# Conditioning pieces of a hybrid trunk layer: a fourfold row fold with one product, one unit later

### What is the reference?

```python
cond = jax.nn.silu(c)                                       # (1, 1024)
mod = (cond @ w_ada[l] + b_ada[l]).reshape(b_, N_SUB, 3, d)  # w_ada: 1024 x 9216
h = modulate(rms_norm(x, norm_gains[l, 0]), mod[:, 0, 0], mod[:, 0, 1])
x = x + 0.5 * mod[:, 0, 2][:, None, :] * swiglu(h, ffn1_w_in[l], ffn1_w_down[l])
h = modulate(rms_norm(x, norm_gains[l, 1]), mod[:, 1, 0], mod[:, 1, 1])
proj = h @ w_in_mix[l]
...                                     # HGRN2 and GLA branches
x = x + mod[:, 1, 2][:, None, :] * (merged @ w_out[l])
h = modulate(rms_norm(x, norm_gains[l, 2]), mod[:, 2, 0], mod[:, 2, 1])
x = x + 0.5 * mod[:, 2, 2][:, None, :] * swiglu(h, ffn2_w_in[l], ffn2_w_down[l])
return rms_norm(x, final_norm)
```

### What does the change do?

Pieces 6 to 11 and 13 to 17 (eleven) are no longer reduced by four products on ACC. GpSimd issues four transfers inside SBUF, which put the four 128 x 128 column quarters of ACC into 32 partitions each of FOLD_IN (128 x 4 x 128), adds the halves and then the quarters into FOLD (128 x 128), and TensorE makes one product with FOLD as the weights and GSEL (128 x 4) as the moving operand. GSEL has a one in column g for partitions 32g to 32g + 31, so that the four groups of 32 rows come out as four columns. ACC is doubled. In the down projection the reduction of piece p (from 6) moves from unit p - 2, block 4, to unit p - 1, block 2; pieces 11 and 12 are both in unit 10, at blocks 2 and 6. VectorE's bias of these pieces moves too. The late pieces move in the same manner. The diff, without the renaming of EPST and of the first ACC buffers:

```diff
@@ -97,7 +97,8 @@
         R4 = sb("R4", [P, TT])
         SS = sb("SS", [P, TT])
         SHD = sb("SHD", [P, DB // 2])
-        EPST = sb("EPST", [P, 1])
+        EPS_GSEL = sb("EPS_GSEL", [P, 5])
+        EPST, GSEL = EPS_GSEL[:, 0:1], EPS_GSEL[:, 1:5]
         LB = sb("LB", [P, HEADS])
         OML = sb("OML", [P, HEADS])
         LBD = sb("LBD", [P, HEADS])
...
@@ -141,11 +142,15 @@
             ((94208, 98304, HO + H_BYTES, HO + H_BYTES + 4096), (32768, 36864, 40960, 45056)))]
         LATE_PIECE = 13
         YF = [place(f"YF{s}", [P, T], 94208 + 2048 * s) for s in range(2)]
-        ACC = place("ACC", [P, AW], 102400)
+        ACC = [[place("ACC0", [P, AW], 102400), place("ACC1", [P, AW], HO + H_BYTES + 8192)],
+               [place("ACC2", [P, AW], 102400), place("ACC3", [P, AW], 100352)]]
+        FOLD_IN = [place("FOLD_IN0", [P, 4, P], HO), place("FOLD_IN1", [P, 4, P], 96256)]
+        FOLD = [place("FOLD0", [P, P], HO + 2048), place("FOLD1", [P, P], 98304)]
+        FOLDED = (6, 7, 8, 9, 10, 11, 13, 14, 15, 16, 17)
 
...
@@ -344,6 +350,15 @@
 
         def ada_buffer(piece, j):
             return ADAW[1 if piece >= LATE_PIECE else 0][j]
+
+        def late(piece):
+            return 1 if piece >= LATE_PIECE else 0
+
+        def ada_acc_tile(piece):
+            return ACC[late(piece)][piece % 2]
+
+        def fold_of(piece):
+            return FOLDED.index(piece) + 1
 
         def mix_banks(j):
             return (2, 3) if j % 2 == 0 else (0, 1)
...
@@ -477,10 +492,15 @@
 
             done(nc.gpsimd.memset(ONES[:, :], 1.0))
             done(nc.gpsimd.memset(IDENT[:, :], 0.0))
-            done(nc.gpsimd.memset(EPST[:, :], EPS))
+            done(nc.gpsimd.memset(EPST, EPS))
             done(nc.gpsimd.memset(GT[:, :, :], 0.0))
             done(nc.gpsimd.memset(RST[:, :], 1.0))
+            nc.gpsimd.memset(GSEL, 0.0).then_inc(sel_ready, 1)
             pool.wait_ge(consts, cn[0])
+            for g in range(4):
+                pool.wait_ge(sel_ready, g + 1)
+                nc.gpsimd.memset(GSEL[32 * g:32 * g + 32, g:g + 1], 1.0).then_inc(sel_ready, 1)
+            pool.wait_ge(sel_ready, 5)
             done(nc.gpsimd.affine_select(out=IDENT[:, :], in_=IDENT[:, :], compare_op=ALU.not_equal, fill=1.0,
                                          base=0, pattern=[[-1, P]], channel_multiplier=1))
             pool.wait_ge(consts, cn[0])
...
@@ -526,8 +546,26 @@
 
             pool.wait_ge(unit_done, 2 * NP)
             pool.wait_ge(u_lo, 1 + NP)
+            def fold_rows(piece):
+
+                f, rows, total = fold_of(piece), FOLD_IN[late(piece)], FOLD[late(piece)]
+                pool.wait_ge(ada_acc, DB * (piece + 1))
+                if f > 1:
+                    pool.wait_ge(folded, f - 1)
+                for g in range(4):
+                    pool.dma_start(rows[32 * g:32 * g + 32, :, :].rearrange("r q m -> r (q m)"),
+                                   ada_acc_tile(piece)[:, g * P:(g + 1) * P]).then_inc(fold_in, 16)
+                pool.wait_ge(fold_in, 64 * f)
+                nc.gpsimd.tensor_tensor(rows[:, 0:2, :], rows[:, 0:2, :], rows[:, 2:4, :], ALU.add).then_inc(half_fold, 1)
+                pool.wait_ge(half_fold, f)
+                if f > 1:
+                    pool.wait_ge(ada_red, FOLDED[f - 2] + 1)
+                nc.gpsimd.tensor_tensor(total[:, :], rows[:, 0, :], rows[:, 1, :], ALU.add).then_inc(folded, 1)
+
             for piece in range(4, LATE_PIECE):
                 load_ada(piece)
+                if piece - 1 in FOLDED:
+                    fold_rows(piece - 1)
             pool.wait_ge(h_lo, 3 * DB)
             nc.gpsimd.memset(SC[:, :], 0.0).then_inc(sc_clear, 1)
             nc.gpsimd.memset(KP[:, :, :], 0.0).then_inc(sc_clear, 1)
...
@@ -559,6 +597,9 @@
             pool.wait_ge(y_lo, 2 * HEADS)
             for piece in range(LATE_PIECE, NP + 7):
                 load_ada(piece)
+                if piece > LATE_PIECE:
+                    fold_rows(piece - 1)
+            fold_rows(NP + 6)
 
 
         @block.tensor
...
@@ -600,8 +641,8 @@
                 whi, wlo = weights(n)
                 for m in range(2):
                     for k in range(nk):
-                        if m == 1 and before is not None:
-                            before(k + 3)
+                        if m == 0 and before is not None:
+                            before(k)
                         w = slice(m * P, (m + 1) * P)
                         ins = three(PS[:, banks[m], :], whi[:, k, w], wlo[:, k, w], ahi[:, kb0 + k, :],
                                     alo[:, kb0 + k, :], first and k == 0, k == nk - 1)
...
@@ -727,10 +768,14 @@
 
             def ada_reduce(piece):
 
+                pe.wait_ge(mod_ready, piece)
+                if piece in FOLDED:
+                    pe.wait_ge(folded, fold_of(piece))
+                    mm(PS[:, 6, 0:4], FOLD[late(piece)][:, :], GSEL, start=True, stop=True).then_inc(ada_red, 1)
+                    return
                 pe.wait_ge(ada_acc, DB * (piece + 1))
-                pe.wait_ge(mod_ready, piece)
                 for m in range(4):
-                    ins = mm(PS[:, 6, m:m + 1], ACC[:, m * P:(m + 1) * P], ONES[:, 0:1], start=True, stop=True)
+                    ins = mm(PS[:, 6, m:m + 1], ada_acc_tile(piece)[:, m * P:(m + 1) * P], ONES[:, 0:1], start=True, stop=True)
                 ins.then_inc(ada_red, 1)
 
             def ada_reduce_at(at, piece):
...
@@ -787,7 +832,11 @@
                     if piece == 2:
                         pe.wait_ge(u_lo, 1 + NP * (which + 1))
                         pe.wait_ge(u_hi, NP * (which + 1))
-                    reducing = ada_reduce_at(4, piece0 + piece) if piece0 is not None and piece0 + piece >= 4 else None
+                    reducing = None
+                    if piece0 is not None and piece0 + piece in (4, 5):
+                        reducing = ada_reduce_at(4, piece0 + piece)
+                    elif piece0 is not None and piece0 + piece > 6:
+                        reducing = ada_reduce_at(2, piece0 + piece - 1)
                     if piece == 2 and q == 1:
                         unit_x(n0 + piece, value0 + piece, banks, UH, UL, kb0, nk, first=False, before=reducing)
                     else:
...
@@ -869,8 +918,10 @@
                 pe.wait_ge(unit_lo, n + 1)
                 whi, wlo = weights(n)
                 for k in range(DB):
-                    if k == 4:
-                        ada_reduce(LATE_PIECE - 2 + piece)
+                    if k == 2:
+                        ada_reduce(LATE_PIECE - 3 + piece)
+                    if k == 6 and piece == 1:
+                        ada_reduce(LATE_PIECE - 1)
                     for m in range(2):
                         w = slice(m * P, (m + 1) * P)
                         for th in range(2):
...
@@ -988,9 +1039,9 @@
 
             def late_reduce(pair, b):
                 def go(k):
-                    if k == 4 + b:
+                    if k == 4:
                         pe.wait_ge(merge, 1 + 3 * (pair - 1) + 2)
-                        ada_reduce(LATE_PIECE + 2 * pair - 4 + b)
+                        ada_reduce(LATE_PIECE + (0 if pair == 2 else 1 + b))
                 return go
 
             for pair in range(DB // 2):
...
@@ -1003,12 +1054,12 @@
                     else:
                         pe.wait_ge(sig_done, 1 + 2 * pair)
                         unit(n + b, n + b + 1, (2 * b, 2 * b + 1), HH, HL,
-                             before=late_reduce(pair, b) if pair >= 2 else None)
+                             before=late_reduce(pair, b) if pair == 3 or (pair, b) == (2, 0) else None)
                 pe.wait_ge(y_lo, 2 * HEADS)
                 pe.wait_ge(y_hi, 2 * HEADS)
                 pe.wait_ge(merge, 1 + 3 * pair)
                 if pair >= 2:
-                    pe.wait_ge(mod_ready, LATE_PIECE + 2 * pair - 2)
+                    pe.wait_ge(mod_ready, LATE_PIECE + (1 if pair == 2 else 3))
                 pe.wait_ge(unit_lo, n + 3)
                 whi, wlo = weights(n + 2)
                 for br in range(2):
...
@@ -1025,6 +1076,8 @@
                 if k % 2 == 0:
                     pe.wait_ge(m_lo, 2 + k // 2)
                     pe.wait_ge(m_hi, 1 + k // 2)
+                if k == 7:
+                    ada_reduce(NP + 5)
 
             pe.wait_ge(sig_done, 9)
             for pair in range(3):
...
@@ -1835,12 +1888,15 @@
 
             def ada_piece(piece):
 
-                dve.wait_ge(ada_red, piece)
+                if piece - 2 in FOLDED:
+                    dve.wait_ge(fold_in, 64 * fold_of(piece - 2))
+                elif piece > 5:
+                    dve.wait_ge(ada_red, piece - 1)
                 for k in range(DB):
                     j = k // 2
                     if k % 2 == 0:
                         dve.wait_ge(ada_in[j], 16 * (piece - 3))
-                    ada_term(k, ACC[:, :], ada_buffer(piece, j)[:, k % 2, :], DB * piece + k)
```

(42 more changed lines are left out.)

### What did one profiled run look like?

The page is one execution under the profiler, slowest core; times in us unless marked ns, Lnnn a source line. Parts: engine busy times, 40 slices in busy tenths (PEclk is TensorE's granted clock), DMA queues, the critical chain, the costliest instruction groups (busy, mean ns, idle before and its releaser), DMA issues.

```text
span 1186.9 us, 18541 instructions
## 1 busy us (share of the span) xinstructions
PE 1158.7 (98%) x7385; PEld 1039.3 (88%) x7385; DVE 781.7 (66%) x1061; ACT 507.5 (43%) x646; POOL 90.7 (8%) x137
## 2 busy tenths in 40 slices
PE   5999999999999999999999999999999999999997
PEld 5789999998889997877887888888999999998887
DVE  5788888767777677566463446755868887863222
ACT  6455554452222466555344322234455544452322
POOL 2000000002220122222010001000000000000000
PEclk8899999999999999999999999999999999999999
DMA  9433333337885131122221457442223333332211
GB/s 353 147 104 108 106 106 106 106 97 264 306 288 179 37 102 44 36 71 72 71 72 36 142 178 245 145 142 72 72 71 107 106 106 106 106 97 98 98 63 71
DMA packets 115126, 143.51 MB, mean 121 GB/s; under 512 B 4084, under 2 KB 102784, under 8 KB 115072
## 3 DMA queue, kind: packets, MB, share of 16 engines
q1 hardware_dynamic: 106800, 113.32, 29.2%
q0 software_dynamic: 8064, 29.36, 7.0%
q10 hardware_dynamic: 208, 0.08, 0.0%
HBM read 140.65 MB, written 2.10 MB: 120 GB/s over the span
## 4 chain that ended last, share of the span: by engine, by line
PE 87%; DVE 7%; ACT 4%; issue 1%; DMA 1%; SPq 0%; DVEq 0%; ACTq 0%
PE PS L819 29%; PE PS L575 16%; PE PS L577 15%; PE PS L576 15%; PE PS L898 1%; PE PS L934 1%; PE PS L620 1%; PE PS L904 1%; PE PS L621 1%; PE PS L622 1%; PE PS L733 1%; DVE ACC L1751 1%; DMA ADA<-in_w_ada_dram 1%; DVE ACC0a L1762 1%; ACT WH L1127 1%
## 5 line engine op out<-in xcount | busy, mean ns | idle before, releaser
L1649 DVE TENSOR_TENSOR WL<-RAW,WH 128x2048 fp32r<-128x2048 f32 (+2 forms) x55 | 120.5, 2191 | 129.4 <-ACT WH L1127 129.3
L575 PE MATMUL PS<-HH,WH 128*128 128x512 f32 (+2 forms) x488 | 186.1, 381 | 4.4 <-DVE HL L1677 3.0
L1127 ACT ACTIVATE WH<-RAW 128x2048 fp32r<-128x2048 f32 (+2 forms) x55 | 100.5, 1828 | 194.3 <-PE PS L577 187.7
L577 PE MATMUL PS<-HH,WL 128*128 128x512 f32 (+2 forms) x488 | 177.8, 364 | 0.0
L576 PE MATMUL PS<-HL,WH 128*128 128x512 f32 (+2 forms) x488 | 177.7, 364 | 0.0
L819 PE MATMUL PS<-HH,WH 128*128 128x256 f32 x576 | 163.3, 284 | 0.3
L819 PE MATMUL PS<-HL,WH 128*128 128x256 f32 x576 | 163.0, 283 | 0.0
L819 PE MATMUL PS<-HH,WL 128*128 128x256 f32 x576 | 163.0, 283 | 0.0
L575 PE MATMUL PS<-UH,WH 128*128 128x512 f32 (+1 forms) x416 | 147.0, 353 | 0.0
L577 PE MATMUL PS<-UH,WL 128*128 128x512 f32 (+1 forms) x416 | 145.8, 351 | 0.0
L576 PE MATMUL PS<-UL,WH 128*128 128x512 f32 (+1 forms) x416 | 145.8, 350 | 0.0
(11 more groups left out here) (320 smaller groups left out, 2244.3 us busy)
## 6 DMA issues: line engine op xcount, KB each, us to landing
RAW<-in_ffn_w_in_dram SPq DMA_DIRECT2D x42, 1024.0 KB, 5.1
ADAW<-in_w_ada_dram POOLq DMA_DIRECT2D x56, 512.0 KB, 5.6
RAW<-in_w_in_mix_dram SPq DMA_DIRECT2D x22, 1024.0 KB, 5.3
RAW<-in_ffn_w_down_dram SPq DMA_DIRECT2D x16, 1024.0 KB, 5.1
ADA<-in_w_ada_dram SPq DMA_DIRECT2D x16, 512.0 KB, 10.5
RAW<-in_ffn_w_down_dram SPq DMA_DIRECT2D x7, 768.0 KB, 4.5
RAW<-in_w_out_dram SPq DMA_DIRECT2D x3, 1024.0 KB, 5.1
XST<-in_x_dram SPq DMA_DIRECT2D x4, 512.0 KB, 5.3
```

Source lines behind the costliest of these rows:

```text
L575: mm(ps, whi, ahi, start=start, stop=False)
L577: return mm(ps, wlo, ahi, start=False, stop=stop)
L1127: A(WH[slot(n)][:, 0:size], RAW[slot(n)][:, 0:size], ACT.Copy).then_inc(unit_hi, 1)
L1649: V.tensor_tensor(WL[s][:, 0:size], RAW[s][:, 0:size], WH[s][:, 0:size].bitcast(F32), ALU.subtract)\
```

### How fast was the old version?

| | |
|---|---|
| Median of three runs | 1189.76 us |
| The profiled execution, its own time | 1188.77 us |
| Its span | 1186.9 us |
| Granted TensorE clock, mean | 0.992 |
| PE busy | 1158.7 us, 98% of the span |
| PEld busy | 1039.3 us, 88% |
| DVE busy | 781.7 us, 66% |
| ACT busy | 507.5 us, 43% |
| POOL busy | 90.7 us, 8% |

### Faster or slower?

New time over old: 1.023, so slower.

| | before | after |
|---|---|---|
| Median | 1189.23 us (4 runs) | 1215.52 us (4 runs, 1214.26 to 1219.72) |
| Span of the profiled execution | 1186.9 us | 1212.4 us |
| Its own time | 1188.77 us | 1214.26 us |
| Mean granted TensorE clock | 0.992 | 0.981 |
| PE busy | 1158.7 us (98%) | 1161.3 us (96%) |

The kernel is slower by a factor of 1.023 (95% interval 1.0216 to 1.0243), 26 us. 1204 us had been forecast, in a range to 1210.

The account below looks back on a forecast made before the run. TensorE, busy 98% of the span, was taken as the bound: 17.8 + 4 + 0.5 - 7.2 = 15 us slower, 1189.8 to 1205 us. Predicted 1204 us, range 1197 to 1210, chance of slower 0.94.

Parts of the forecast that it names:

- The saving: Down projection reductions: two records in place of eight cost about 0.25 us, not 0.90 us; eleven pieces give back 7.2 us.
- The wait for the bias: Units 6 to 10, block 2: TensorE stalls for the previous piece's bias, behind VectorE's split of weights; 17.8 us.
- The late fold of piece 6 and the late loads of piece 8: GpSimd's fold, about 8 us, makes piece 6 late in unit 5 and piece 8's loads late ahead of unit 6; 4 us.
- The output projection: In the output projection, the change was taken to add 0.5 us.

### Why was the prediction right in direction and too small?

**The main cause.** The change is slower because TensorE stops at the reductions of the first down projection. It waits 16.7 us for the bias of the piece before and 6.9 us for a fold that GpSimd had not finished, and loses another 6.9 us at half clock behind the three longest of these waits. Against these 30.5 us stand 7.6 us saved in products: 22.9 us net. Between the two profiled spans lie 25.5 us, of which 0.9 us were there before the first changed reduction (piece 4's reduction starts at 288.81 us before, at 289.68 us after). Of the 1.7 us that are left, 0.6 us are three single products at half clock. About 1.0 us lies in how waits are counted: each of the six runs from the modelled end of a product (0.39 us, or 0.28 us for 256 columns), 0.16 us after the next would have started at the full pace. A wait of 0.6 us at one old reduction is gone and one of 0.3 us at a late single product is new, so about 0.4 us is not assigned.

That the stops are the cause is shown by removal. With the single products written to two banks in turn, so that none waits for the bias of the piece just before, and with the fold's transfers left out as well, the kernel took 1186.5 us in place of 1215.5 us. With the two banks alone it took 1207.5 us, with the transfers left out alone 1208.7 us. Neither delay is the cause by itself: take one away and TensorE waits for the other, 16.0 us for the fold in one case, 20.0 us for the bias in the other.

Point by point (units are the eleven stretches of the first down projection, counted from 0; a block is six products of a unit):

- *The saving, forecast at 7.2 us for eleven pieces.* Right: with one product in the old place and no fold the kernel was 7.6 us faster than before.
- *The wait for the bias, forecast at 17.8 us, with the long waits in units 6 and 9.* Right in mechanism, and in size but for unit 6: units 6 to 10 waited 7.1, 0.85, 1.8, 5.3 and 1.7 us, 16.7 us in all, where 7.5, 0.8, 2, 5.5 and 2 us had been said. In unit 6 the agreement is luck. With the fold's transfers left out, and so no wait in unit 5, that wait was 10.4 us and the other four were the same: 20.0 us. The wait in unit 5 held TensorE back by more than the late loads held back the bias, which took 3.3 us off. This could be read from the diff with two rows of the trace: the wait on `mod_ready` stayed at the head of the reduction, while the bias that serves it moved into the same unit, behind VectorE's split of weights. In unit 8 TensorE gets to block 2 2.8 us into the unit (370.5 us), while the split, which waits for the unit before and for ScalarE and then takes 2.3 us, ends 4.6 us into it (372.35 us).
- *The late fold of piece 6 and the late loads of piece 8, forecast at 4 us from a fold of about 8 us.* Too small, the first of two steps that failed. The fold took 11.9 us (312.38 to 324.25 us), and the wait in unit 5 alone was 6.9 us. TensorE came to the product at 317.6 us, so a fold of 8 us would have cost it 2.8 us. Of the 11.9 us, 6.4 us were the wait for the landing and 2.4 us one addition, which took 0.45 to 0.79 us in the later folds of the down projection. That addition ran beside a VectorE subtraction that was itself 0.5 us longer than usual (last section). The four transfers of 64 KB are issued right behind 2 MB of loads on the same queue. The last fold, with no loads ahead of it, waited 1.64 us (last row below, against the row above it, where loads are ahead).
- *The clock.* No term stood for it, the second step that failed and the larger one: a wait was priced at its own length. Behind each of the waits of 5.3 us and more the products ran at 1.2 GHz for 4 to 6 us, which made every such wait 2 to 3 us dearer, 6.9 us in all. Behind the waits of 0.85 and 1.8 us the granted clock stayed at 1.00. The Trainium skill, page "TensorE: Matmul & The Clock Gate", section "What's actually happening", says the same of the mechanism: an idle array is gated to half rate, and activity releases it. By that rule the price of a wait is its length and a slow stretch behind it, as the trace shows. The length of the wait does not settle it alone: with two banks the clock also fell behind waits of 2.7 and 4.3 us, at a cost of 1.4 and 1.6 us, and with two banks and no transfers behind one of 1.0 us that eight one-column records followed.
- *The output projection, forecast at 0.5 us.* The trace shows 0.3 us.

GpSimd timeline of the kernel after, the fold of piece 16 and, four transfers later, that of piece 17:

```profile
792.95 0.73 POOL L559 TENSOR_TENSOR FOLD_IN<-FOLD_IN 128x256 f32<-128x256 f32 x1 [6.12 <-DMA FOLD_IN<-ACC]
...
798.60 0.73 POOL L559 TENSOR_TENSOR FOLD_IN<-FOLD_IN 128x256 f32<-128x256 f32 x1 [1.64 <-DMA FOLD_IN<-ACC]
```

Two readings fit the long wait: the transfers stand behind the loads, or the traffic slows them. While the fold of piece 6 waited, the DMA engines were busy all the time (344 GB/s), and still 0.93 busy at the fold of piece 16; at the last fold they were 0.36 busy (104 GB/s). In the fold of piece 6 VectorE had the last of the loads ahead at 319.72 us, and the transfers were reported at 321.08 us. The Trainium skill, page "DMA: Bandwidth & Descriptors", section "Queues, rings and completion order", states that the increment of a completion semaphore lands only after every earlier write of the same DMA engine, across its queues. By that rule a small transfer issued behind large loads is reported no sooner than they are, and the trace agrees with it; another issuing queue would not by itself help. No run here issued the same transfers from another queue or without the loads ahead, so the share of each reading stays open.

With fold and clock put right (6.9 us in place of 4 us, and 6.9 us more) the sum would have been 17.8 + 6.9 + 6.9 + 0.5 - 7.2 = 24.9 us, where 26.3 us were measured. With the fold alone put right it would have been 18.0 us, or 1207 us; it is the missing term for the clock that took the result beyond the range.

### What carries over to other kernels?

When work moves along an in-order engine, list every semaphore that the moved instruction waits on and find where the producer of each stands now: here the data had a unit more of slack, but the release of the one accumulator bank had moved to after the point where it was wanted. A helper engine that issues loads in order must not wait for a landing between them; its whole cycle (here 13.2 us: issues, landing, additions) has to be shorter than the unit that it serves (11.2 us). Price a TensorE wait with the slow products that may stand behind it: 2 to 3 us here behind waits of 5 us and more, 1.4 to 1.6 us behind three shorter ones (1.0, 2.7 and 4.3 us), nothing behind those of 0.8 to 1.8 us otherwise. Do not judge one of two parallel delays by removing it alone: the single removals gave 8.0 and 6.8 us, the pair 29.0 us.

### What did the runs show of the hardware that was not expected?

- Transfers of 64 KB inside SBUF, issued by GpSimd behind its own 512 KB loads, kept it waiting 3.7 to 6.5 us for the landing in ten folds, and 1.6 us in the last one, with no such loads ahead.
- GpSimd additions and VectorE work with two operands in SBUF slow each other. In the kernel after, GpSimd's 128 x 128 addition at 321.92 us took 2.38 us beside a VectorE split that itself took 2.81 us; in later folds such an addition took as little as 0.45 us, and other splits of this size take 2.29 us. With the transfers left out, a VectorE addition of 128 x 512 took 0.98 us beside a GpSimd addition and 0.69 us two microseconds later (timeline of that kernel):

```profile
331.50 0.73 POOL L556 TENSOR_TENSOR FOLD_IN<-ACC 128x256 f32<-128x256 f32 x1
331.81 0.98 DVE L1705 TENSOR_TENSOR S<-S,SG 128x512 f32<-128x512 f32 x1 [0.70 <-ACT SG L1186]
334.15 0.69 DVE L1705 TENSOR_TENSOR S<-S,SG 128x512 f32<-128x512 f32 x1 [0.69 <-ACT SG L1186]
```

  The Trainium skill, page "GPSIMD Engine Reference", section "Key points", names this contention for VectorE instructions with two SBUF inputs, and the trace agrees.
- In the kernel with two banks and no transfers the products fell to half clock (0.12 to 0.21 us apart) about 2 us after a wait of only 1.0 us followed by a reduction of eight one-column records, while waits of 0.85 and 1.8 us ahead of a four-column product left the clock at 1.00 in the kernel after. Which of the two, the wait or the records, brought it down is open. With two banks the clock fell behind waits of 2.7 and 4.3 us ahead of a four-column product (0.76 and 0.72 in the windows that hold them), and not behind those of 0.8 and 1.3 us.
